# Low parts of the weights all on VectorE, and TensorE multiplying an idle buffer during the first load

## The edit

All 24 low parts of GpSimd go into VectorE's `lo_to`, in the order of the units, with one semaphore for all. The first row half of `x` loads in two halves of its columns, and the gain of the first norm follows it on SyncE's queue instead of GpSimd's. GpSimd issues its loads of `par` and `causal` after the first norm's two roots, instead of before them. VectorE fills an idle buffer with ones, and TensorE multiplies it four times into a bank that is free, ahead of the first norm's transposes.

```diff
@@ class Plan
-        def add(block, w, n0, k0, k1, share=False):
-            if share and k0 % 4 == 0:
-                self.by_pool.add(len(self.units))
+        def add(block, w, n0, k0, k1):
...
-        for u in (self.M1, self.F[1], self.F[2], self.M2, self.XA, self.F[3]):
-            self.by_pool.add(u + 1)
@@ def sync_program
         if u >= STAGES:
-            e.wait_ge(*lo_sem(s, plan, u - STAGES))
+            e.wait_ge(s.lo, u - STAGES + 1)
...
-    e.dma_start(m.x[:, 0, :], d["x"][0:P, :]).then_inc(s.x0, 16)
+    for half in range(2):
+        cols = slice(512 * half, 512 * half + 512)
+        e.dma_start(m.x[:, 0, cols], d["x"][0:P, cols]).then_inc((s.x0_left, s.x0_right)[half], 16)
+    e.dma_start(m.pre_gain[:], d["ffn1_norm"].partition_broadcast(P)).then_inc(s.gain0, 16)
     e.dma_start(m.ident[:], d["consts"][:, slice(*CONST_COLS["ident"])]).then_inc(s.ident, 16)
     load(0)
     load(1)
@@ def tensor_program
-            e.wait_ge(*lo_sem(s, plan, u))
+            e.wait_ge(s.lo, u + 1)
...
+    e.wait_ge(s.warm, 1)
+    idle = m.act_buf[0][0]
+    for _ in range(4):
+        mm(m.pair[3][:, 0:512], idle[:, 0:P], idle[:, 512:1024], True, True)
     e.wait_ge(s.ident, 16)
     norm_turn(0, 0, 0)
@@ def scalar_program
-    e.wait_ge(s.x0, 16)
+    e.wait_ge(s.x0_left, 16)
     square(m.x, 0, 0)
+    e.wait_ge(s.x0_right, 16)
     square(m.x, 0, 1)
@@ def vector_program
     def lo_to(n):
         for u in range(done[0], min(n, plan.n)):
-            if u in plan.by_pool:
-                continue
             w, slot = plan.width(u), u % STAGES
...
-    e.wait_ge(s.x0, 16)
+    e.memset(m.act_buf[0][0][:], 1.0).then_inc(s.warm, 1)
+    e.wait_ge(s.x0_left, 16)
+    e.wait_ge(s.x0_right, 16)
     mean_square(0, 0)
@@ def gpsimd_program
-    def lop_to(n):
-        for u in range(done[0], n):
-            if u not in plan.by_pool:
-                continue
-            w, slot = plan.width(u), u % STAGES
-            e.wait_ge(s.hi, u + 1)
-            e.tensor_tensor(m.w_lo[slot][:, 0:w], m.stage[slot][:, 0:w], m.w_hi[slot][:, 0:w].bitcast(F32), ALU.subtract).then_inc(s.lop, 1)
-        done[0] = max(done[0], n)
...
-    e.dma_start(m.pre_gain[:], d["ffn1_norm"].partition_broadcast(P)).then_inc(s.gain, 16)
-    e.dma_start(m.par[:], d["params"]).then_inc(s.par, 16)
-    e.dma_start(m.causal[:], d["consts"][:, slice(*CONST_COLS["causal"])]).then_inc(s.par, 16)
     e.wait_ge(s.pow, 1)
     root(0, 0)
     root(0, 1)
+    e.dma_start(m.par[:], d["params"]).then_inc(s.par, 16)
+    e.dma_start(m.causal[:], d["consts"][:, slice(*CONST_COLS["causal"])]).then_inc(s.par, 16)
     gain(1, "mix_norm")
     root(1, 0)
-    lop_to(plan.M1 + 2)
     root(1, 1)
...
```

More of the change, by code:

```diff
@@ L88 @@
 SEMS = """
-    x0 x1 ident par gain c_mix alibi poolc mem gpost out load0 load1 load2 load3 load4 load5
-    hi lo lop used half pow zero pow2
+    x0_left x0_right x1 ident par gain0 gain c_mix alibi poolc mem gpost out load0 load1 load2 load3 load4 load5
+    hi lo used half pow zero pow2 warm
     sq ms rt xr tr nhi nlo xup
@@ L231, in __init__ @@
     def __init__(self, d, m):
-        self.units, self.by_pool = [], set()
+        self.units = []
         self.F, self.DOWN = [], []
@@ L236, in kn, with whole @@
             return w.rearrange("(k p) n -> p k n", p=P)
-        def add(block, w, n0, k0, k1, share=False):
-            if share and k0 % 4 == 0:
-                self.by_pool.add(len(self.units))
+        def add(block, w, n0, k0, k1):
             self.units.append(Unit(block, k0, k1, [(slice(0, P), slice(0, block.nw), kn(w)[:, k0:k1, n0:n0 + block.nw])]))
-        def whole(w, K, n0, nw, form, hi, lo, pair, share=False):
+        def whole(w, K, n0, nw, form, hi, lo, pair):
             kc = min(K, UNIT // nw)
@@ L246, in whole @@
             for k0 in range(0, K, kc):
-                add(b, w, n0, k0, min(K, k0 + kc), share)
+                add(b, w, n0, k0, min(K, k0 + kc))
         def ffn(n, gate, up, down, pairs):
@@ L278, in __init__ @@
         whole(w_in, DC, IN["iq"], 512, "cols", *h, 1)
-        whole(w_in, DC, IN["mx"], 512, "cols", *h, 0, True)
-        whole(w_in, DC, IN["mv"], 512, "rows", *h, 1, True)
-        whole(w_in, DC, IN["mo"], 512, "rows", *h, 0, True)
+        whole(w_in, DC, IN["mx"], 512, "cols", *h, 0)
+        whole(w_in, DC, IN["mv"], 512, "rows", *h, 1)
+        whole(w_in, DC, IN["mo"], 512, "rows", *h, 0)
         for name in ("ga", "gb"):
             for b in range(2):
-                whole(w_in, DC, IN[name] + 512 * b, 512, "cols", *h, 1 - b, True)
+                whole(w_in, DC, IN[name] + 512 * b, 512, "cols", *h, 1 - b)
         va = d["w_proj_a"].rearrange("(g j q) n -> g q j n", g=2, j=4)
@@ L304, in __init__ @@
         whole(w_in2, DC, 0, 512, "cols", *h, 3)
-        whole(w_in2, DC, 512, 512, "cols", *h, 0, True)
-        whole(w_in2, DC, 1536, 512, "cols", *h, 3, True)
+        whole(w_in2, DC, 512, 512, "cols", *h, 0)
+        whole(w_in2, DC, 1536, 512, "cols", *h, 3)
         for k in (4, 6):
@@ L327, in __init__ @@
             self.load_at.append(total[u % STAGES])
[L328 to L331, removed]
     def width(self, u):
@@ L360, in part_at @@
     return 4 * norm + 2 * t + half + 1
-def lo_sem(s, plan, u):
-    return (s.lop if u in plan.by_pool else s.lo), plan.lo_at[u]
 def rows_done(s, plan, stage, t, half):
@@ L1320, in normed @@
         if t == 0:
-            e.wait_ge(s.gain, 16 * (i + 1))
+            e.wait_ge(s.gain if i else s.gain0, 16 * max(i, 1))
         e.wait_ge(s.rt, 2 * i + t + 1)
@@ L1810, in gpsimd_program @@
 def gpsimd_program(e, s, m, d, plan):
-    done, chained = [0], [0]
+    chained = [0]
     def link(ins):
@@ L1880, in gpsimd_program @@
     gain(2, "ffn2_norm")
-    lop_to(U + 28)
     e.wait_ge(s.c_mix, 64)
@@ L1884, in gpsimd_program @@
     e.tensor_tensor(m.mo[:], m.mo[:], bcast(m.head_g[:], 1, T), ALU.mult).then_inc(s.mog, 1)
-    lop_to(U + 39)
     e.wait_ge(s.hss, 1)
@@ L1888, in gpsimd_program @@
     root(2, 0)
-    lop_to(plan.F[1] + 2)
     root(2, 1)
@@ L1894, in gpsimd_program @@
     root(3, 0)
-    lop_to(plan.F[2] + 2)
     root(3, 1)
@@ L1906, in gpsimd_program @@
     root(5, 0)
-    lop_to(plan.M2 + 2)
     post_root(0, 1)
@@ L1920, in gpsimd_program @@
     e.dma_start(flat(m.inv), d["consts"][:, slice(*CONST_COLS["inv_count"])]).then_inc(s.poolc, 16)
-    lop_to(U + 18)
     e.wait_ge(s.pow2, 1)
@@ L1937, in gpsimd_program @@
     root(6, 0)
-    lop_to(plan.XA + 2)
     post_root(1, 1)
@@ L1946, in gpsimd_program @@
     root(7, 0)
-    lop_to(plan.F[3] + 2)
     post_root(2, 1)
```

## The program it belongs to

```python
def reference(x, ...):
    # first block
    x = x + 0.5 * swiglu_ffn(x, ffn1_norm, ffn1_w_gate, ffn1_w_up, ffn1_w_down)
    h = rms_norm(x, mix_norm)
    (aq, ak, av, iq, ik, iw, mx, mv, mi, mf, mo, ga, gb) = split_columns(h @ w_in)
    ya = dsa_attention(q, k, v, iq, ik, iw)      # top 64 keys per row, picked by index scores
    yb = mlstm_branch(mx, mv, mi, mf, mo, ...)   # a width-4 convolution, then a gated scan
    merged = sigmoid(ga) * (ya @ w_proj_a) + sigmoid(gb) * (yb @ w_proj_b)
    x = x + merged @ w_out
    x = x + 0.5 * swiglu_ffn(x, ffn2_norm, ffn2_w_gate, ffn2_w_up, ffn2_w_down)
    # second block
    x = x + 0.5 * rmsnorm(swiglu(rmsnorm(x, ffn1_pre_g_2), ...), ffn1_post_g_2)
    x = x + rmsnorm(attention_and_pool(rmsnorm(x, mix_pre_g_2)), mix_post_g_2)
    x = x + rmsnorm(memory_cross_attention(rmsnorm(x, xa_pre_g_2), mem), xa_post_g_2)
    x = x + 0.5 * rmsnorm(swiglu(rmsnorm(x, ffn2_pre_g_2), ...), ffn2_post_g_2)
    return x
```

## The kernel as it stood

| what | value |
|---|---|
| time, median of 3 (lowest to highest) | 1189.48 us (1189.33 to 1191.98) |
| the profiled execution, its own time and its span | 1189.25 us, 1187.4 us |
| TensorE (PE) busy, share of the span | 1141.6 us, 96% |
| VectorE (DVE) busy | 700.5 us, 59% |
| ScalarE (ACT) busy | 554.8 us, 47% |
| GpSimd (POOL) busy | 134.0 us, 11% |
| low parts on VectorE, L1299 | 351, mean 1261 ns |
| a 128x256 TENSOR_SCALAR on VectorE, L1572, at 293.66 us | 0.41 us |
| low parts on GpSimd, L1827 | 24, mean 2703 ns |
| TensorE waiting for a GpSimd low part | 1.4 us |

### Profiler output for the unedited kernel

One profiled execution on the slowest core, in us unless ns is written; L12 is line 12 of the kernel. 1 busy time (PEld: TensorE's weight loads), 2 busy tenths in 40 slices (PEclk: granted clock), 3 DMA queues, 4 the chain that ended last, 5 costly groups with the idle time before them and its releaser, 6 DMA issues.

```text
span 1187.4 us, 17705 instructions
## 1 busy us (share of the span) xinstructions
PE 1141.6 (96%) x7518; PEld 1031.4 (87%) x7518; DVE 700.5 (59%) x768; ACT 554.8 (47%) x719; POOL 134.0 (11%) x99
## 2 busy tenths in 40 slices
PE   6999999889899999999999999999999998999998
PEld 5999988877789889998889999888987986999986
DVE  5665644589726665565475575454847537665643
ACT  5544443553743444444354454445746435544441
POOL 1000001444310100000030000014232003000000
PEclk9999999999899999999999999999999999999999
DMA  8756555444444476656566565538344534666550
GB/s 294 226 178 197 187 182 157 161 162 125 133 124 139 141 241 180 181 175 201 173 223 220 160 218 193 192 125 310 125 160 159 196 107 131 217 186 196 179 176 36
DMA packets 112335, 209.71 MB, mean 177 GB/s; under 512 B 8688, under 2 KB 18048, under 8 KB 112128
## 3 DMA queue, kind: packets, MB, share of 16 engines
q1 hardware_dynamic: 109568, 198.60, 52.8%
q0 software_dynamic: 2688, 9.98, 2.5%
HBM read 207.50 MB, written 1.05 MB: 176 GB/s over the span
## 4 chain that ended last, share of the span: by engine, by line
PE 82%; DVE 9%; ACT 3%; POOL 2%; issue 2%; DMA 1%; DVEq 0%; SPq 0%; POOLq 0%; ACTq 0%
PE pair L421 80%; DVE w_lo L1299 3%; PE pair L425 1%; ACT w_hi L942 1%; DVE xr L1325 1%; DMA stage<-in_ffn_w_gate 1%; ACT xr L948 1%; DVE work L1563 1%; POOL stat L1845 1%; DVE work L1546 1%; DVE top L1561 0%; POOL xr L1933 0%; DVE xr L1495 0%; DVE xr L1575 0%; DVE x L1395 0%
## 5 line engine op out<-in xcount | busy, mean ns | idle before, releaser
L1299 DVE TENSOR_TENSOR w_lo<-stage,w_hi 128x1024 fp32r<-128x1024 f32 x351 | 438.2, 1261 | 271.0 <-ACT w_hi L942 270.0
L942 ACT CAST w_hi<-stage 128x1024 fp32r<-128x1024 f32 (+1 forms) x375 | 387.5, 1047 | 336.6 <-PE pair L421 327.0
L421 PE MATMUL pair<-h_hi,w_hi 128*128 128x256 f32 x1504 | 426.4, 284 | 2.9 <-POOL w_lo L1827 1.4
L421 PE MATMUL pair<-h_lo,w_hi 128*128 128x256 f32 x1504 | 423.6, 282 | 0.0
L421 PE MATMUL pair<-h_hi,w_lo 128*128 128x256 f32 x1504 | 423.0, 281 | 0.0
L421 PEld LDWEIGHTS pair<-h_hi,w_hi 128*128 128x128 f32 x1504 | 285.6, 190 | 7.9 <-issue 5.1
L421 PEld LDWEIGHTS pair<-h_hi,w_lo 128*128 128x128 f32 x1504 | 285.5, 190 | 0.0
L421 PEld LDWEIGHTS pair<-h_lo,w_hi 128*128 128x128 f32 x1504 | 285.2, 190 | 0.3
L421 PE MATMUL pair<-w_hi,f_hi 128*128 128x512 f32 x352 | 139.1, 395 | 0.0
L421 PE MATMUL pair<-w_lo,f_hi 128*128 128x512 f32 x352 | 138.7, 394 | 0.0
L421 PE MATMUL pair<-w_hi,f_lo 128*128 128x512 f32 x352 | 138.4, 393 | 0.0
(11 more groups left out here) (254 smaller groups left out, 913.5 us busy)
## 6 DMA issues: line engine op xcount, KB each, us to landing
stage<-in_ffn_w_gate SPq DMA_DIRECT2D x88, 512.0 KB, 4.5
stage<-in_ffn_w_up SPq DMA_DIRECT2D x88, 512.0 KB, 4.4
stage<-in_ffn_w_down SPq DMA_DIRECT2D x88, 512.0 KB, 4.0
stage<-in_w_in SPq DMA_DIRECT2D x52, 512.0 KB, 4.3
stage<-in_w_out SPq DMA_DIRECT2D x16, 512.0 KB, 3.7
stage<-in_xa_wkv SPq DMA_DIRECT2D x16, 512.0 KB, 4.5
stage<-in_xa_wq SPq DMA_DIRECT2D x8, 512.0 KB, 4.3
stage<-in_xa_wo SPq DMA_DIRECT2D x8, 512.0 KB, 3.6
```

What stands on the lines that cost most here:

```text
L421: return e.matmul(o, l, r, start=start, stop=stop, skip_group_check=True)
L942: e.copy(m.w_hi[u % STAGES][:, 0:w], m.stage[u % STAGES][:, 0:w]).then_inc(s.hi, 1)
L1299: e.tensor_tensor(m.w_lo[slot][:, 0:w], m.stage[slot][:, 0:w], m.w_hi[slot][:, 0:w].bitcast(F32), ALU.subtract).then_inc(s.lo, 1)
```

## A guess before measuring

TensorE was taken to bound the kernel nearly everywhere (busy 1141.6 of 1187.4 us), VectorE the first mixer; -1.0 + 4.6 - 4.2 - 2.0 - 1.4 + 1.15 = -2.85 us gave 1186.6 us, range 1182.0 to 1192.0.

## On the chip

About level: a run takes 0.27% less time than it did.

| what | before | after |
|---|---|---|
| time, median of 10 (lowest to highest) | 1191.01 us (1189.33 to 1192.53) | 1187.74 us (1186.47 to 1188.38) |
| ratio, with its 95% interval | | 0.9973 (0.9963 to 0.9983) |
| the profiled execution, its own time and its span | 1189.25 us, 1187.4 us | 1187.07 us, 1185.2 us |
| PE, DVE, POOL busy | 1141.6, 700.5, 134.0 us | 1146.1, 707.5, 69.0 us |

The kernel became faster by 0.27%, some 3.3 us. One execution of a kernel of the experiments had a granted clock of 0.556 from start to end and took 1877.62 us; it is left out of the times.

What follows compares the result with a forecast made beforehand.

Steps and rivals of the forecast that it cites:

- the sum: Whole kernel: -1.0 + 4.6 - 4.2 - 2.0 - 1.4 + 1.15 = -2.85 us.
- nine low parts more on VectorE: First mixer, before the convolution's product: 1.15 us each, five taken by VectorE's idle time of 5.05 us, four after it.
- four of them in its critical stretch: First mixer, after VectorE's idle time and before the convolution's product: four more low parts on VectorE cost +4.6 us.
- two instructions that no longer stand still: First mixer: 128x256 operations of 2.49 and 2.52 us, otherwise 0.41 us, give back 4.2 us without GpSimd.
- 2.0 us wait for the gate's sum: First mixer: without GpSimd the stretched 4x256 operation of 5.48 us gives back this TensorE wait, -2.0 us.
- 1.4 us wait for a GpSimd low part: TensorE's one wait for a low part made by GpSimd goes, -1.4 us.
- two small loads leave the first weight tile's way: Start: gain row goes ahead of the tile, but two small GpSimd loads leave its way, -1.0 us.
- the tile decides: Start: everything hangs on the first weight tile, landing 7.45 us after issue; VectorE's third low part (1.15 us) follows last.
- the idle multiplications give nothing: Start: they raise the clock early, but TensorE only gets sooner to a wait for the same low parts; no gain.
- one low part more before row 1's norm: Entries of the stages: one more low part on VectorE, showing in the first mixer alone, +1.15 us.

## Afterwards

### Why the prediction was right, and where its steps were wrong

**The cause.** GpSimd's low parts held up VectorE, and taking them away is what made the kernel faster. VectorE instructions with two operands in SBUF, and a TENSOR_SCALAR from SBUF to SBUF, that met a GpSimd subtraction already under way stood still until it had finished: 5.48 us instead of 0.41 for a 4x256 operation, 2.49 and 2.52 instead of 0.35 and 0.43 for 128x256 ones, 3.43 instead of 1.22 for a low part. Where VectorE's instruction had begun first, by 0.1 us, it took its usual 1.22 us, and GpSimd's took 3.37 us instead of 2.40 alone. With all low parts on VectorE and the old start the kernel took 1185.19 us, 0.9956 of the kernel before (0.9943 to 0.997). With the changed kernel's work untouched and GpSimd subtracting beside it on a spare tile, the same stretching was back and the time was 1194.49 us against 1187.74. Two of its nine executions had the changed kernel's mean granted clock and took some 2 us more than it, the others a lower clock and 5 to 9 us more. In the one trace of it, 5.1 us of standing still in the first mixer met a TensorE wait that grew by 5.2 us. That it was GpSimd's slower low parts that TensorE had to wait for is thereby out as the main cause: of that kind there was one wait of 1.4 us.

The Trainium skill, "SBUF — State Buffer", section "Who interferes with whom", states that a VectorE instruction with two SBUF inputs contends with a GpSimd instruction that reads SBUF, that the one which begins first holds the shared ports for its whole length, that a TENSOR_SCALAR can enter a two-port mode, which contends as well, and that an instruction with one SBUF input outside those modes doesn't. The traces agree: stretched low parts end 1.07 and 1.09 us after GpSimd's, about their own length, at the entries of the stages the engine that began second is the one that took longer, and the search for the eight largest, with one input, took 0.43 us beside a GpSimd low part as without one.

**Time and sum.** The prediction was 1186.6 us within 1182.0 to 1192.0, a gain of 2.85 us; 1187.74 us was measured, a gain of 0.27%, and the sum came out near it partly by luck, because errors of its steps cancelled. In the two traces the start came to +0.55 us where the sum had -1.0, the first mixer to -3.0 where it had -3.0, and the stage entries to +0.1 where it had +1.15.

**The first mixer.** The prediction had nine low parts more on VectorE before the convolution's product, four of them in its critical stretch for +4.6 us, against 4.2 us from two instructions that no longer stand still, a 2.0 us wait for the gate's sum and a 1.4 us wait for a GpSimd low part: -3.0 us in all. From the mixer's entry to its last attention work the shift was 1.43 to -1.57 us, so -3.0 us. The way there was another, though. Up to the product it was -4.7 us, from 1.43 to -3.23 us. A low part of 2.19 us instead of 1.22 had also stood still and was not in the sum, and ahead of the 2.0 us wait it was not one instruction but two: the gate's sum itself took 2.40 us instead of 0.41. Behind the product 1.7 us were given back, from -3.23 to -1.57 us, of which the sum had nothing: 1.5 us because TensorE's clock fell to half after a wait of 2 us where it had stayed up before, and a remainder that was not taken apart. Why the clock fell there stays open: with the first norm's gain loaded from GpSimd's queue, and the rest as changed, the same waits came and it stayed up.

**The start.** The prediction took 1.0 us off because two small loads leave the first weight tile's way. That the tile decides was right: with and without the new start, unbroken matmuls began 8.27 or 8.28 us after it landed. But the step failed: in the changed kernel the tile landed 0.6 us later and unbroken matmuls began at 17.96 us instead of 17.37. It had left out that x as two transfers puts one more issue ahead of the tile. With x in one load and the rest as changed the tile landed at 8.15 us, 0.9 us before that of the kernel before, which is the size predicted; but kernels with the same transfers at the start began between 17.19 and 18.09 us, so the split of x is the likely cause and not a settled one. That the idle multiplications give nothing was right: without them the transposes took 1.94 us instead of 1.23 and the unbroken matmuls began 0.13 us later, with a tile that landed 0.13 us later.

**The entries of the stages.** The prediction had one low part more before row 1's norm, showing in the first mixer alone, for 1.15 us. It showed at three entries: +0.88 us at the first mixer, +0.89 at the second feed-forward and +0.39 at the third. At the other three the change gained, 0.33 us at the second mixer, 0.63 over the cross attention and 1.07 at the last feed-forward: there VectorE's own low part took 3.42 or 3.43 us behind GpSimd's, just ahead of the norm's transposed parts. Which engine had begun first divides the six: at the three that lost, VectorE's low part had begun 0.08 to 0.11 us ahead of GpSimd's and took its usual 1.22 us, so taking GpSimd's away freed nothing there; at the three that gained, GpSimd's had begun 0.37 us ahead. The losses at two more entries and the gains at three were missed, and all six together are +0.1 us.

### What to carry to other kernels

Work that is given to GpSimd beside a busy VectorE is not free: look in VectorE's timeline for an instruction several times as long as its like, and whether it ends about its own length after the end of a GpSimd instruction. If it does, the price of the offload is what VectorE stood still, where VectorE sets the end, and not GpSimd's busy time. Where VectorE's instruction begins first it is GpSimd that waits, so moving the work back gains nothing there. A gain in a stretch with waits is to be followed to the stretch's end, since TensorE's clock may fall behind another wait than before.

### What the runs showed of the hardware

- A GpSimd subtraction of 1.28 us on a tile that nobody reads cost the convolution's product on VectorE 1.05 us, and 65.0 us less GpSimd work (134.0 less 69.0) was worth more than the 18.8 us of VectorE work that came for it.
- The granted clock fell to the 1.2 GHz level after a TensorE wait of 2.0 us in the changed kernel (0.62 and 0.53 in the two windows behind it) and stayed at 1.00 after a wait of the same length in the kernel before. The waits ahead of it don't explain that: the changed kernel had two for VectorE there, 1.5 and 0.2 us, the kernel before 0.5 and 0.8, but a variant of the changed kernel with 1.6 and 0.2 us kept its clock at 1.00.
- The idle multiplications of 6.2 us made the transposes fast (1.23 us), but after 2.4 us without any, the matmuls that began at 12.67 us were slow again from 14.0 us on (0.43 us apart instead of 0.23, at a granted clock of 0.50), until the engine had to wait anyway.
- One VectorE instruction of 0.41 us waited behind three GpSimd subtractions in a row, to 0.29 us after the end of the third (5.48 us in all): it did not get in between them.
